# Step order of the attention head pairs, buffer counts and issue ranks of a fused decoder-block kernel

## The diff under test

The two steps of pattern 2 of head pairs 0 and 1 now come after the four steps of their patterns 0 and 1. The 12 far halo chunks are put down over steps 0 to 2, four to a step, instead of six in step 0 and six ahead of step 1. Rings shrink: `hb` 4 to 2, `lr` 4 to 2, `E` 6 to 4, `gs` 3 to 2; the two spare x buffers, `gbc`, `junk` and `hb` no longer share memory with `acc1`, `E` or `gs`, and the waits that this sharing needed are gone. The scheduler gets a lateness by kind (`LATE`), other numbers of PSUM banks kept spare by kind (`SPARE`), a patience of 0 instead of 0.1, and an attention lag of 3 instead of 5. The arithmetic is the same.

```diff
@@ -26,12 +26,14 @@
 F_LNG, F_LNB, F_GQ, F_GK, F_EPS, F_EPS64, F_W = 0, 8, 16, 19, 22, 23, 24
 
 NW = 8
-NXO, NXH, NHB, NST = 6, 4, 4, 3
-NSQ, NLR, NE = 4, 4, 6
-NGS, NTY = 3, 2
+NXO, NXH, NHB, NST = 6, 4, 2, 3
+NSQ, NLR, NE = 4, 2, 4
+NGS, NTY = 2, 2
 NVG, NVN, NSA = 8, 4, 3
 NGL, NOT = 4, 3
 N_STEPS = 12
+STEPS = ((0, 0), (0, 1), (1, 0), (1, 1), (0, 2), (1, 2)) + tuple((hp, p) for hp in (2, 3) for p in range(3))
+STEP_OF = {step: s for s, step in enumerate(STEPS)}
 N_GATES = 32
 N_EARLY = 8
 EARLY_PACE = (8, 11)
@@ -108,7 +110,9 @@
 
     def op(self, kind, engine, size, late=0.0, ready=(), **more):
         ops = self.kinds.setdefault(kind, [])
-        one = Op(kind, engine, len(ops), size, self.pos + late, tuple(ready), **more)
+        if kind in SPARE:
+            more["spare"] = SPARE[kind]
+        one = Op(kind, engine, len(ops), size, self.pos + late + LATE.get(kind, 0), tuple(ready), **more)
         ops.append(one)
         return one
 
@@ -216,24 +220,22 @@
 
     def att(self, s, pair, lag):
         self.pos += 1
-        hp, p = s // 3, s % 3
+        hp, p = STEPS[s]
         nbo = NCH // PATTERNS[p][1]
         m = self.count("sc")
         where = dict(hp=hp, p=p, step=s, blocks=tuple(pair))
         groups = {(r * (nbo + 1) + c + pc) // 4 for r, c in pair for pc in range(2)}
         tiles = self.tiles_needed(s, pair)
         sc = self.op("sc", "T", 0.34, 0, (("qn", tiles), ("pv", m + 1 - NE)), take=2, spare=1, after=tiles, **where)
-        self.op("ex", "A", 1.24, 0.1, (("sc", m + 1), ("pv", m + 1 - NE), ("hb", NCH)), src=sc, gives=True, **where)
+        self.op("ex", "A", 1.24, 0.1, (("sc", m + 1), ("pv", m + 1 - NE)), src=sc, gives=True, **where)
         self.op("mk", "V", 0.88, 0.2, (("ex", m + 1), ("cm", 1)), **where)
         pv = self.op("pv", "T", 0.47, lag, (("mk", m + 1), ("vc", max(self.v_of_group[s, g] for g in groups))), take=1, **where)
         ready = [("pv", m + 1)]
         if p:
-            ready.append(("ac", self.pairs_of_step[s - 1]))
+            ready.append(("ac", self.pairs_of_step[STEP_OF[hp, p - 1]]))
         elif hp >= 2:
             ready.append(("yb", 4 * (hp - 1)))
-        elif hp == 1:
-            ready.append(("tp", 2 * NCH))
-        else:
+        elif hp == 0:
             ready.append(("gs", N_EARLY))
         self.op("ac", "V", 1.16 if p else 0.71, lag + 0.1, ready, src=pv, gives=True, **where)
         self.pairs_of_step[s] = m + 1
@@ -441,7 +443,14 @@
         self.ends = ends
 
 
-PATIENCE = 0.1
+PATIENCE = 0
+
+
+LATE = {"a1": 1.8, "ac": -1.8, "bg": 8.4, "bn": -6.4, "ev0": -3.2, "ev1": 6.9, "ex": -3.8, "ez": 5.6,
+        "fl": -9.9, "fw": 1, "gea": -6.7, "gev": 1.5, "gp": 3.9, "hT": -0.6, "mk": 1.4, "norm": 8.1,
+        "pv": -0.2, "qn": -1.1, "rs": -0.2, "sc": -1.1, "sp": -1.5, "sq": -3.6, "ss": -2.3, "tp": -5.1,
+        "v": 2.4, "vc": -0.9, "vg": 1, "yb": -1.7}
+SPARE = {"a1": 0, "bg": 2, "fo": 0, "gp": 1, "qk": 0, "sc": 1, "sp": 2, "tp": 1, "ug": 0, "v": 0}
 TABLE = {"rs": "exp", "ex": "exp", "ez": "exp", "fl": "exp", "vg": "gelu", "gu": "gelu", "th": "gelu"}
 ON_POOL = ("ln", "gm", "mt", "rd", "va")
 LINK = {"x": 1.45, "gs": 0.9, "ci": 0.4, "cb": 0.9, "cm": 1.7, "wv": 6.5, "wo": 6.5}
@@ -481,11 +490,12 @@
     now = rest
     late_halo = [halo[ci] for ci in range(11, -1, -1)]
     ends = []
+    o.credit = 1
     for n in range(N_STEPS):
         o.weights_of(n + 2)
         after = []
         if n + 1 < N_STEPS:
-            nq, after = o.step(n + 1, 2, 5)
+            nq, after = o.step(n + 1, 2, 3)
             mixed = []
             for i in range(max(len(nq), len(now))):
                 if i < len(now):
@@ -494,17 +504,13 @@
                     mixed.append(nq[i])
         else:
             mixed = now
-        if n == 0:
-            run(mixed, 4, late_halo[:6])
-        elif n == 1:
-            for task in late_halo[6:]:
-                task()
-            run(mixed)
+        if n < 3:
+            run(mixed, 6, late_halo[4 * n:4 * n + 4])
         else:
             run(mixed, 4, ends)
             ends = []
-        if n % 3 == 2:
-            ends = [lambda g=g, hp=n // 3: o.fin(hp, g) for g in range(4)]
+        if STEPS[n][1] == 2:
+            ends = [lambda g=g, hp=STEPS[n][0]: o.fin(hp, g) for g in range(4)]
         now = after
     o.credit = N_GATES
     o.fill(0)
@@ -658,35 +664,28 @@
         qT0, off = m.at("qT", [128, T], BF16, off)
         kT0, off = m.at("kT", [128, 2 * T], BF16, off)
         self.sq, off = m.ring("sq", NSQ, [128, 512], BF16, off)
-        lr, off = m.ring("lr", 3, [128, 512], F32, off)
+        self.lr, off = m.ring("lr", NLR, [128, 512], F32, off)
         self.Vaug, off = m.at("Vaug", [128, 32, 2, 128], BF16, off)
         qT1, off = m.at("qT1", [128, T], BF16, off)
         kT1, off = m.at("kT1", [128, 2 * T], BF16, off)
-        b0 = off
-        acc_b, off = m.at("acc1", [128, 2, T], F32, b0)
+        xt2, _ = m.ring("xt2", 2, [128, D], F32, off)
+        acc_b, off = m.at("acc1", [128, 2, T], F32, off)
         a0 = off
         acc_a, off = m.at("acc", [128, 2, T], F32, a0)
         self.early, _ = m.ring("early", N_EARLY, [128, 512], F32, a0)
         ty0 = off
         self.ty, off = m.ring("ty", NTY, [128, 512], F32, off)
-        gs, off = m.ring("gs", 2, [128, 512], F32, off)
-        E, off = m.ring("E", 4, [128, 2, 2, 2, 128], BF16, off)
-        late = off
-        E2, off = m.ring("E2", 2, [128, 2, 2, 2, 128], BF16, late)
-        gs2, off = m.ring("gs2", 1, [128, 512], F32, off)
+        self.gs, off = m.ring("gs", NGS, [128, 512], F32, off)
+        self.E, off = m.ring("E", NE, [128, 2, 2, 2, 128], BF16, off)
         wb, off = m.ring("wr_b", 1, [128, 8, 128], BF16, off)
-        xt2, end = m.ring("xt2", 2, [128, D], F32, late)
-        assert end == off
-        lr2, off = m.ring("lr2", 1, [128, 512], F32, off)
-        self.sta, off = m.ring("sta", NSA, [128, 64], F32, off)
-        self.E, self.gs, self.wr, self.lr = E + E2, gs + gs2, self.wr + wb, lr + lr2
-        xt, off = m.ring("xt", 4, [128, D], F32, yb)
-        self.xt = xt + xt2
-        self.gbc, off = m.at("gbc", [128, D], F32, b0)
+        self.wr = self.wr + wb
+        self.gbc, off = m.at("gbc", [128, D], F32, off)
         self.junk, off = m.at("junk", [128, D], BF16, off)
         self.hb, off = m.ring("hb", NHB, [128, D], BF16, off)
-        self.st, off = m.ring("st", NST, [128, 4], F32, off)
-        assert off <= a0
+        self.st, _ = m.ring("st", NST, [128, 4], F32, off)
+        self.sta, off = m.ring("sta", NSA, [128, 64], F32, off)
+        xt, _ = m.ring("xt", 4, [128, D], F32, yb)
+        self.xt = xt + xt2
         self.qk_bufs = ((qT0, kT0), (qT1, kT1))
         self.accs = (acc_a, acc_b)
 
@@ -1059,8 +1058,6 @@
                 q.wait_ge(S["ln_ok"], i + 1)
                 sc.activation(lr, lr, AF.Exp, scale=-0.5).then_inc(S["rs_ok"], 1)
             elif kind == "ex":
-                if i % NE >= 4:
-                    q.wait_ge(S["hb_ok"], o.own_at[NCH - 1])
                 if i >= NE:
                     q.wait_ge(S["pv_mm"], i + 1 - NE)
                 for h in range(2):
@@ -1190,17 +1185,16 @@
                     if one.hp == 0:
                         q.wait_ge(self.g_early, 16 * N_EARLY)
                     if one.hp == 1:
-                        q.wait_ge(S["tp_mm"], 2 * NCH)
-                        q.wait_ge(S["hb_ok"], 2 * NCH)
+                        q.wait_ge(S["hb_ok"], o.own_at[NCH - 1])
                     ve.tensor_copy(av, ov).then_inc(S["acc_ok"], 1)
                 else:
-                    q.wait_ge(S["acc_ok"], o.pairs_of_step[one.step - 1])
+                    q.wait_ge(S["acc_ok"], o.pairs_of_step[STEP_OF[one.hp, one.p - 1]])
                     ve.tensor_tensor(av, ov, av, ALU.add).then_inc(S["acc_ok"], 1)
```

More of the change, by code:

```diff
@@ L130, in weights_of @@
         if s < N_STEPS and s not in self.step_w:
-            c = COL_QKV + s % 3 * 1536 + s // 3 * 128
+            c = COL_QKV + STEPS[s][1] * 1536 + STEPS[s][0] * 128
             self.step_w[s] = [self.load(f"l{n}", "w_in", c + 512 * j, 2 * j + s % 2, late=late + 0.1 * j, pace=pace[j]) for j, n in enumerate("qkv")]
@@ L199, in tiles_needed @@
     def tiles_needed(self, s, pair):
-        p = s % 3
+        p = STEPS[s][1]
         d = PATTERNS[p][1]
@@ L274, in fin @@
         where = dict(hp=hp, g=g)
-        bg = self.op("bg", "T", 1.73, 0, ((load.kind, load.i + 1), ("ac", self.pairs_of_step[3 * hp + 2] - 1)), take=1, spare=1, **where)
+        bg = self.op("bg", "T", 1.73, 0, ((load.kind, load.i + 1), ("ac", self.pairs_of_step[STEP_OF[hp, 2]] - 1)), take=1, spare=1, **where)
         self.uses(bg, (self.fin_w[hp],))
         self.op("ez", "A", 0.63, 0.1, (("bg", k + 1), ("yb", k + 1 - NTY)), src=bg, **where)
-        self.op("fw", "V", 1.4, 0.2, (("ez", k + 1), ("ac", self.pairs_of_step[3 * hp + 2])), **where)
+        self.op("fw", "V", 1.4, 0.2, (("ez", k + 1), ("ac", self.pairs_of_step[STEP_OF[hp, 2]])), **where)
```

(6 more changed lines are left out.)

## The computation

```python
h = _rmsnorm(x, norm_g[l])
proj = jnp.einsum('bsd,dn->bsn', h, w_in[l])            # D_MODEL 1024, N_IN 10240
a_u, a_v, a_gate, b_qkv, b_gate, g_a, g_b = jnp.split(proj, split_pts, axis=-1)
ya = _gmlp_sgu(a_u, a_v, ...) * jax.nn.silu(a_gate)     # chunked causal spatial gating
ya = jnp.einsum('bsc,cd->bsd', ya, w_oa[l])
qkv = b_qkv.reshape(bsz, seq, B_NPAT, 3, B_HEADS, B_HEAD_DIM)
# 8 heads of 64; PATTERNS (window, dilation) = (128, 1), (512, 4), (2048, 16)
yb = _dilated_mixture(qkv, ...)                         # q, k RMS-normed; query t attends
                                                        # t, t-d, ..., t-window; patterns summed
yb = jnp.einsum('bsc,cd->bsd', yb * jax.nn.silu(b_gate), w_ob[l])
merged = jax.nn.sigmoid(g_a) * ya + jax.nn.sigmoid(g_b) * yb
x = x + jnp.einsum('bsd,de->bse', merged, w_out[l])
```

## Where the time went without the edit

| | us |
|---|---|
| time, median of 3 runs (lowest to highest) | 956.1 (955.1 to 956.75) |
| time of the profiled execution | 954.71 |
| span of the slowest core, core 2 (all cores) | 953.7 (946.2 to 953.7) |
| busy, core 2: TensorE (PE) | 909.7 |
| VectorE (DVE) | 635.0 |
| ScalarE (ACT) | 500.2 |
| GpSimd (POOL) | 182.7 |

### One profiled run, no edit

How to read it: one execution, slowest core, us unless ns; L and a number is a source line. 1 busy time by engine, 2 the same in 40 slices (tenths; PEclk the granted TensorE clock), 3 DMA queues, 4 the chain that set the end, 5 groups by cost and what they waited for, 6 DMA issues and landing times.

```text
span 953.7 us, 20533 instructions; the slowest of 8 cores (946.2 to 953.7 us)
## 1 busy us (share of the span) xinstructions
PE 909.7 (95%) x7164; PEld 521.4 (55%) x7264; DVE 635.0 (67%) x924; ACT 500.2 (52%) x875; POOL 182.7 (19%) x240
## 2 busy tenths in 40 slices
PE   2889999999999999999999999999999999999998
PEld 1446656675656765656756694454444444444443
DVE  4658986568866578666698787987788632323343
ACT  4658866657676657666677748743333322222100
POOL 6531400000000000000001000114445434333200
PEclk9899999999999999999999999999999999999999
DMA  8797512121311212211107012011212294432297
GB/s 249 204 236 218 140 34 46 24 57 23 68 34 35 57 23 46 56 26 32 24 13 121 15 29 51 1 40 29 44 24 39 44 236 103 109 91 67 85 301 256
DMA packets 34324, 79.34 MB, mean 83 GB/s; under 512 B 3888, under 2 KB 5040, under 8 KB 34224
## 3 DMA queue, kind: packets, MB, share of 16 engines
q0 software_dynamic: 15216, 26.61, 17.8%
q1 hardware_dynamic: 16560, 43.00, 13.4%
q10 hardware_dynamic: 2448, 8.40, 3.0%
HBM read 87.83 MB, written 16.78 MB: 110 GB/s over the span
## 4 chain that ended last, share of the span: by engine, by line
PE 87%; DMA 4%; issue 3%; ACT 3%; DVE 2%; POOL 1%; SPq 0%; DVEq 0%; ACTq 0%; POOLq 0%
PE pb L908 20%; PE pb L1015 14%; PE pb L926 14%; PE pb L1001 11%; PE pb L962 7%; PE pb L1023 6%; PE pb L953 5%; PE pb L938 3%; PE pb L982 3%; PE pb L914 2%; DMA xt<-xh 2%; DMA xt<-xo 1%; DMA wr<-w_in 1%; PE pb L899 1%; PE pb L992 1%
## 5 line engine op out<-in xcount | busy, mean ns | idle before, releaser
L908 PE MATMUL pb<-hTo,wr 128*128 128x512 bf16 x727 | 176.8, 385 | 7.2 <-DMA wr<-w_in 2.1
L1051 ACT ACTIVATE sq<-pb 128x512 bf16<-128x512 f32 (+1 forms) x120 | 70.1, 585 | 113.7 <-PE pb L908 113.5
L1068 ACT ACTIVATE E<-pb 128x512 bf16<-128x512 f32 x192 | 102.8, 591 | 22.6 <-PE pb L938 22.6
L820 POOL DMA_DIRECT2D wr<-w_in x68 | 37.6, 554 | 402.2 <-PE pb L908 233.4
L908 PEld LDWEIGHTS pb<-hTo,wr 128*128 128x128 bf16 x768 | 70.9, 99 | 79.2 <-issue 7.8
L1001 PE MATMUL pb<-hTo,wr 128*128 128x512 bf16 x501 | 110.1, 379 | 0.6
L926 PE MATMUL pb<-wr,hTo 128*128 128x128 bf16 x1536 | 107.4, 221 | 0.8 <-ACT E L1068 0.8
L926 PEld LDWEIGHTS pb<-wr,hTo 128*128 128x128 bf16 x1536 | 97.9, 120 | 5.8 <-issue 1.3
L1161 DVE SCALAR_TENSOR_TENSOR kT<-pb,cf,lr 128x512 bf16<-128x512 f32 (+1 forms) x72 | 71.0, 986 | 39.9 <-ACT lr L1060 39.3
L1198 DVE TENSOR_TENSOR acc<-pb,acc 128x512 f32<-128x512 f32 x64 | 71.3, 1114 | 24.2 <-PE pb L953 24.0
L1058 ACT ACTIVATE lr<-pb,cf 128x512 f32<-128x512 f32 (+1 forms) x120 | 81.3, 678 | 9.0 <-PE pb L914 4.5
(11 more groups left out here) (88 smaller groups left out, 1360.1 us busy)
## 6 DMA issues: line engine op xcount, KB each, us to landing
wr<-w_in POOLq DMA_DIRECT2D x68, 256.0 KB, 4.7
xt<-xo SPq DMA_DIRECT2D x16, 512.0 KB, 8.7
xt<-xh SPq DMA_DIRECT2D x16, 512.0 KB, 5.3
gl<-gates SPq DMA_DIRECT2D x32, 256.0 KB, 2.8
xf<-xo ACTq DMA_DIRECT2D x16, 512.0 KB, 5.7
out<-ot SPq DMA_DIRECT2D x16, 512.0 KB, 5.3
gates<-gs SPq DMA_DIRECT2D x24, 256.0 KB, 2.1
gates<-early SPq DMA_DIRECT2D x8, 256.0 KB, 11.9
```

Source lines behind the costliest of these rows:

```text
L908: ins = tn.matmul(ps[:, 0:one.n], w[:, kc, :], src[:, kc, one.t0:one.t0 + one.n], start=(kc == 0), stop=(kc == 7))
L1068: sc.activation(self.E[i % NE][:, h].rearrange("p b c q -> p (b c q)"), self.bank[one.src.banks[h][1]][:], AF.Exp, scale=8.0).then_inc(S[" ...
```

## A guess before measuring

The prediction took TensorE to bound nearly the whole span, with its work unchanged; 4 us of idle time won minus 1 us for shallower rings made about 3 us less, 953.0 us, with a range of 946 to 962 us.

## Measured

New time over old: 0.990, so faster.

The changed kernel took 945.4 and 946.2 us; the kernel before took 955.85 us (median). The ratio is 0.990, with a 95% interval of 0.988 to 0.992, so about 9.5 us (1.0%) faster. Two further executions, with the four cores of one die at a mean granted clock of 0.815 to 0.86, took 1,092 and 1,115 us; such executions are left out of every time and ratio here, of all kernels.

What follows compares the result with a forecast made beforehand.

Steps and rivals of the forecast that it cites:

- 4 us of gains: TensorE idle time expected back: 1.5 us at 50 to 75 us, 1 before, 0.5 at 100 to 125, about 1 elsewhere.
- 1 us for smaller rings: Mid-attention: two `lr` buffers lengthen VectorE's 55.2 us of waits for rsqrt tiles, priced at 1 us on TensorE.
- The pool of 44 us: Whole span: TensorE busy for 909.7 of 953.7 us, so only 44 us idle and the slow clock can give anything.
- the start up to 24 us stays: Before 24 us: 18.9 us of TensorE idle time; first waits hang on own chunks, which the change doesn't move.
- The 1 us expected back from 24 to 50 us: Between 24 and 50 us: 1 of TensorE's 5.1 us idle time comes back; granted clock there was 0.87.
- 1.5 us for 50 to 75 us: Between 50 and 75 us, with DMA engines full: 1.5 of TensorE's 2.9 us idle time comes back.
- the later halo loads: What the change moves: the load of far halo chunks, from two steps to three.
- The 0.5 us for 100 to 125 us: VectorE busy for 24.15 of 25 us, TensorE for 24.44; spreading halo chunks buys at most about half a microsecond.
- about 1 us of the other small gaps: TensorE's other small idle gaps: about 1 us back from the new ranks, given as an estimate.
- The strongest way to the other side: Mid-attention: fewer buffers and no spare q/k bank cost TensorE 2% of 420 us, about 962 us; slower overall 0.27.

## Afterwards

### Why the direction was right and the size was not

The forecast was 953.0 us in a range of 946 to 962 us, 3 us faster, as 4 us of gains minus 1 us for smaller rings. The measured gain is 9.5 us, three times that, and the result lies at the low edge of the range. The main cause is the new ranks of the static scheduler: with the step order, halo plan, rings and memory of the change kept and only the old ranks, spare banks, patience and lag put back, the kernel took 956.6 us, 0.3% slower than before; with them it is 1.0% faster. They are worth 1.28%, about 12 us. The rings and the memory took back about 5 us, and the step order with the spread halo makes up the other 2 us, by ratios whose intervals overlap. That the direction came out right has luck in it: the forecast's 4 us of gains would not have covered the 4.8 us that the rings cost.

- That TensorE bounds the span, that its work stays and that idle time and slow clock are what can be won was right. The pool of 44 us was read too large, since that core's trace lacks about 100 of 7,264 matmuls: core 5, with all of them and a span of 953.5 us, was busy for 917.3 us, which leaves 36 us. On core 0, also with a full trace, TensorE was busy for 914.2 us before and 914.9 us after, while the mean core's lost time (time beyond back-to-back matmuls) fell from 52.3 to 45.0 us.
- That the start up to 24 us stays was right. The 1 us expected back from 24 to 50 us did not come: lost time up to 50 us was 29.0 us before and 29.9 us after.
- The forecast gave 1.5 us for 50 to 75 us; the mean core lost 3.1 us there before and 0.4 after, 2.7 us won. The stretch was well chosen, but the reason given, the later halo loads, was wrong. With the old step order and old halo plan put back under the new ranks the stretch still lost only 0.3 us; with the old ranks under the new steps it lost 6.4 us. What the ranks changed is the order of the queues. Before, ScalarE waited 6.2 us on the mean core between 50 and 75 us for halo chunks that the DMA hadn't brought yet, with squares of q and k tiles behind them in its queue, and TensorE waited 2.0 us for ScalarE; after, 1.6 and 0.2 us. So the wait did hang on the DMA, as the forecast's reading of the full DMA engines suggests, but the transfers were not lightened (DMA share 1.04 before and 1.02 after): the work that waits for them stands elsewhere in the queues. The smaller rings and the new memory brought a second stall there: under the old ranks TensorE then waited 3.7 to 3.9 us for normed chunks, in the kernel before not at all, and with the new ranks, where one chunk's transposes alternate with one gate projection, not at all either.
- The 0.5 us for 100 to 125 us was about right in size (1.1 us lost before, 0.5 after), but 75 to 100 us gave it back (0.3 before, 1.0 after). VectorE's busy time there fell from 24.15 to 21.31 us of 25. The step order with the spread halo is worth 0.1 to 0.2% (0.992 without it against 0.990 with it; 1.005 against 1.003 under the old ranks), and in neither pair are the intervals apart.
- The term that failed most is "about 1 us of the other small gaps" from the new ranks. Beside the kernel with the old ranks they lowered the mean core's lost time by 10.8 us: 6.0 between 50 and 75 us, 0.9 up to 150 us, 0.9 from 150 to 550 us and 3.1 after it, where attention hands over to branch A. The last part comes with the spare banks, patience and lag: with only the lateness by kind emptied the stretch after 550 us lost 1.2 us, with the new ranks in the prologue only it lost 3.8. It isn't nameless: of the 4.1 us lost there before, 2.1 us were waits for `vn` and `WT` of VectorE at the start of branch A. From 150 to 550 us the whole change won 2.4 us, more than the ranks give: with the rings alone the stretch lost 14.2 us, with the step order and spread halo added 12.6, with the ranks as well 11.7.
- The cost of the rings was priced at 1 us, by longer waits of VectorE for `lr` in mid-attention. Rings and memory alone cost 4.8 us (ratio 1.005), and not there: those waits were 55.2 us before and 56.3 us with two buffers, and lost time from 150 to 550 us moved from 14.1 to 14.2 us. The cost lay up to 150 us, 2.9 us of it between 50 and 75 us. It fits two `hb` buffers between norm and transpose, since TensorE's waits for normed chunks in that stretch rose from nothing to 3.9 us, but which ring did it, or whether the new memory had a part, wasn't tried. In the whole change the `lr` waits even halved, to 27.2 us.
- The strongest way to the other side, too little slack for the static order, so that 2% of 420 us of mid-attention go, didn't come: the stretch from 150 to 550 us lost 11.7 us instead of 14.1. Its sum was off as well, since 8.4 us more than 956.1 us is 964.5 and not 962 us.
- Why the slowest core gained more than the mean: before, the cores began their first scores between 70.5 and 79.3 us and kept that distance to the end (946.2 to 953.7 us); after, between 65.7 and 71.5 us (part of that step is order: 4 us less work is queued ahead of them). Lost time of the worst core fell by 10.5 us against 7.3 us on the mean.

The shares of the ranks: those of the prologue alone gave 0.77 of 1.28%, and the lateness alone, in another cut, 0.62%. The two cuts overlap, and which kind's lateness or spare count acts isn't settled.

### What to carry to other kernels

When engines run in a fixed order from a scheduler, price a change of ranks by stretches: compare what the bounding engine has in a row with how its feeders deliver. Look at the feeders' queues too: between 50 and 75 us TensorE lost 3.1 us here while ScalarE stood before chunks that hadn't landed, and 0.4 us once the order spared ScalarE most of that. A long steady stretch (2.4 us in 400 here, 1.3 of them waits) and the joint of two phases (3.0 us) can give more together than the stall that catches the eye. A ring's size should be judged where its producer is late, here the first 150 us, and not where its consumer's waits are largest.

### What the runs showed of the hardware

A stall can cost more than its wait. With the old ranks put back in the changed kernel, TensorE waited 3.02 and 1.19 us for chunks, and the next eight q or k matmuls took 3.41 us, where eight take 1.89 us at full clock; the granted clock of the stretch was 0.93, which means that part of it ran at 1.2 instead of 2.4 GHz. Timeline of TensorE, core 1, old ranks:

```profile
56.83 0.61 PE L895 MATMUL pb<-cbf,hb 128*128 128x128 bf16 x8 [3.02 <-DVE hb L1137]
58.63 0.77 PE L895 MATMUL pb<-cbf,hb 128*128 128x128 bf16 x8 [1.19 <-DVE hb L1137]
59.23 3.41 PE L904 MATMUL pb<-hTo,wr 128*128 128x512 bf16 x8
62.47 1.89 PE L958 MATMUL pb<-hTo,wr 128*128 128x512 bf16 x8
```

So the 4.2 us of waits drew another 1.5 us behind them. With only the lateness by kind emptied, waits of 2.05 and 1.19 us were followed by eight such matmuls in 3.12 us. In the changed kernel a wait of 1.39 us in the same place left the clock at full. The Trainium skill, "TensorE: Matmul & The Clock Gate", Part 1, states that a block sets the matmul clock by how busy the engine has recently been, with half rate as the lower state; the trace agrees, 3.41 against 1.89 us.

The same page, Part 1, states that the clock of a whole die goes to 13/16 once three of its cores run dense matmuls. The profiled execution of the changed kernel differs from it, and the measurement decides: with all eight cores at work the granted clock was 1.00 in every stretch from 50 to 900 us, and groups of eight matmuls of 512 columns followed each other after 1.73 us, which is 216 ns each.
